# A fused decoder layer on one core: the first expert product taken from scaled rows on chip, and three orders of the mixer rearranged

## The chip, the cores and the metric

One Trainium2 chip, one of its cores. The program is launched once. The metric is the device time in microseconds, the median of the runs shown. In the profile the engines are called PE (TensorE, matrix products), PEld (its weight loads), DVE (VectorE), ACT (ScalarE), POOL (GpSimd) and SP (SyncE, which here only issues DMAs); SPq, ACTq and POOLq are DMA issues on an engine's queue.

## The reference, cut to what matters

One layer over 512 positions of width 1024, all in fp32:

```python
mod = c_act @ ada_w + ada_b                    # six vectors: shift, scale, gate, twice
h = rmsnorm(x, norm_mix_g) * (1 + sc_a) + sh_a
proj = h @ w_in                                # all heads' inputs in one product
o_gla = gla_mixer(...)                         # chunked gated linear attention, 4 heads
o_swa = swa_sink_mixer(...)                    # sliding window attention, 8 heads
x = x + gt_a * (concat(o_gla, o_swa) @ w_out)
h = rmsnorm(x, norm_ffn_g) * (1 + sc_f) + sh_f
y = hier_moe(h, ...)    # top 1 of 4 groups, top 2 of its 8 experts, each (1024 -> 256 -> 1024)
x = x + gt_f * y
return rmsnorm(x, final_norm_g)
```

So each position goes to 2 of 32 experts. An expert has three weights of 1 MB (gate, up, down).

## The kernel before, in words

Every engine runs its own instruction stream, and they meet at semaphores. Positions lie in four blocks of 128 (`b` or `n` is the block).

The mixer stage (up to about 300 us) is written as one list, `MIXER_ORDER`. Each engine walks the same list and does its own part of every entry, so the list sets the order on all engines at once. `proj, ch, b` is the input projection of one column chunk (TensorE L1611, copied out by ScalarE L825). `ada_sum, i` is VectorE's sum for one half of a modulation vector (L1036 to L1046), which reads `ada_w` in halves of 1 MB, three in flight. `mod, i` is the product that spreads this sum over the partitions (L1656, L1660), with a copy by ScalarE (L832 to L836). Products of `proj` and `mod` take turns on two banks, and one waits for the copy of the one before the last (`turn_free`). `_projected(n, ...)` is a block's mixer: decay (`gla_decay`), softmax scaling and transposes of the attention's probabilities (`probs_turn`, VectorE L1190, TensorE L1712), transposes of the linear attention's operands (`gla_operands`), `attn_value`, `gla_scores`, `gla_output`. Then follow `gate_scale` (VectorE L1253, L1255), the transposes `mix_turn` (L1775) and the output projection `out_proj, b, half, ks` (L1789): with `ks` 4 the first four of its eight terms, with 8 the rest, or all eight if the list has no entry with 4. `bias_sum` and `bias` (VectorE L1137 to L1139, TensorE L1820) fold the second shift into the router's bias.

Small vectors are loaded by DMAs on ScalarE's queue (`small_loads`, L777); the router's weights `wr` and biases `br` among them are issued after the copies of `proj, 0, 2` and `proj, 0, 3`. All count on one semaphore, `small_in`, for which `amp` and `decay_logit` wait.

Then comes routing. `norm2` gives each row's factor, `x_turn` (L1802) and `router` (L1815) the logits, VectorE picks two experts per row (from L1292), `count` (L1865) counts places within each expert, `ids` (L1828) collects the row numbers of each expert's tile. `rows, b` scales the block's rows by their factor on ScalarE into `xn` (two buffers) and stores them to `h_rows` in DRAM. An expert's tile has 64 rows, and tiles run in pairs; GpSimd gathers a pair's rows from `h_rows` into `hg` (L701), TensorE transposes them (`turn`, L1879), ScalarE and VectorE scale and shift them into `heT` (L959, L1113).

The first pair isn't gathered. `pick, b` makes a 0/1 selection times the row factor from the row's place (VectorE L1330), and `first, b, i` (L1839) multiplies it with the unscaled rows `xres` as weights, read at a stride of 8 elements, so that selection, scaling and transposition are one product:

```python
rows = xres[:, b, :].rearrange("t (p k) -> t k p", k=KD)
for k in range(4 * i, 4 * i + 4):
    mm = pe.matmul(ps[5 + i][...], rows[:, k, :], picked[:, b, :], start=b == 0 and k % 4 == 0, ...)
```

The expert stage runs 33 tiles. TensorE's loop per tile `n`: gate and up product (L1890, L1891), then, behind the second tile of a pair, `turn` of the next pair, then the down product of tile `n - 1` (L1903), then transposes of tile `n`'s hidden rows (L1896). VectorE multiplies (`product`, L1480) and scales the results (`give`, L1486), GpSimd scatters them to `y_rows` (L706). Weights go through six slots. SyncE loads slots 0 to 3 while the mixer ends. For slots 4 and 5 it waits until all rows are stored (L540). After that it loops over the tiles: it waits for tile `n - 6`'s gate and up product, loads gate and up (L506), waits for its down product, loads down (L514). Slot 5's gate weights lie in the memory that `xn` had.

## Time and profile before

| what | us |
|---|---|
| median of 3 runs | 579.31 (577.73 to 581.16) |
| profiled execution | 580.07 |
| its span, first to last instruction | 578.3 |
| PE busy | 507.7 (88%) |
| DVE busy | 288.2 (50%) |
| ACT busy | 150.0 (26%) |

The rows below are from that one execution. Times count from the first instruction. A busy PE isn't a PE at its peak, as ends of matrix products are modelled. The bracket behind a row of a timeline gives the engine's idle time just before it and whose work ended that idle time. A row of a timeline begins with start and duration; a row of the windows has the stretch and its length, then the busy time of PE, PEld, DVE, ACT and POOL in it (with the number of instructions), the granted clock of TensorE as a share of 2.4 GHz, the busy share of the DMA engines and what they moved in GB/s. A row of the groups has busy time and mean duration in ns.

### The profile page before, as it was taken

The page shows a single profiled execution, that of the slowest core. Times are in us where ns is not written, and L with a number is a line of the kernel's source. Part 1 is how long each engine was busy: PE and PEld are TensorE (multiplying, and loading weights), DVE is VectorE, ACT ScalarE, POOL GpSimd, SP SyncE. Part 2 cuts the span into 40 slices and gives each one's busy share as a digit, 9 for nine tenths or more (in the row PEclk, how much of TensorE's full clock was granted, in tenths as well). Part 3 has the DMA queues.
Part 4 walks back from the last instruction along what each step waited for, and adds up shares of the span by engine and source line. Part 5 has one row for each costly group of instructions (what it writes and reads, how often), then busy time and mean ns, then how long its engine had stood idle before and what let it go on. Part 6 is the DMA issues. An engine that isn't in the chain of part 4 may idle for free.

```text
span 578.3 us, 7283 instructions
## 1 busy us (share of the span) xinstructions
PE 507.7 (88%) x2676; PEld 292.1 (51%) x2676; DVE 288.2 (50%) x716; ACT 150.0 (26%) x372; POOL 77.9 (13%) x127
## 2 busy tenths in 40 slices
PE   0489899979999998999999999999797997777982
PEld 0435474435656655455579555555453553343430
DVE  4597667794747465454564257233031322213285
ACT  2401134334425271122132322222021221111221
POOL 5000000000100000001110422222121222111101
PEclk9999989999999998999999999999798999999997
DMA  8996899732950005791018899999999999999883
GB/s 287 377 347 231 284 348 349 248 116 67 283 233 2 1 1 218 309 368 50 1 73 314 320 420 398 413 415 405 399 415 415 394 414 417 403 372 419 334 322 145
DMA packets 57838, 163.72 MB, mean 283 GB/s; under 512 B 10238, under 2 KB 13839, under 8 KB 50890
## 3 DMA queue, kind: packets, MB, share of 16 engines
q1 hardware_dynamic: 46632, 147.95, 67.2%
q0 software_dynamic: 6048, 12.21, 5.7%
q10 hardware_dynamic: 5122, 3.08, 1.8%
q8 instruction: 22, 0.36, 0.3%
q14 instruction: 14, 0.11, 0.1%
HBM read 154.96 MB, written 16.58 MB: 297 GB/s over the span
## 4 chain that ended last, share of the span: by engine, by line
PE 66%; DMA 17%; SPq 7%; DVE 4%; issue 2%; ACT 1%; ACTq 1%; POOL 1%; POOLq 0%; DVEq 0%
PE ps L1611 21%; PE ps L1890 11%; PE ps L1789 10%; DMA ring<-in_w_up 9%; PE ps L1903 5%; DMA early<-in_w_up 3%; PE ps L1839 3%; DMA xres<-in_x 2%; DMA wide<-y_rows 2%; PE ps L1879 2%; SPq L506 2%; SPq L514 1%; SPq L512 1%; PE ps L1815 1%; SPq L510 1%
## 5 line engine op out<-in xcount | busy, mean ns | idle before, releaser
L1611 PE MATMUL ps<-ring,hreg 128*128 128x512 f32 (+1 forms) x320 | 132.5, 570 | 4.6 <-ACT early L832 2.5
L1611 PEld LDWEIGHTS ps<-ring,hreg 128*128 128x128 f32 x320 | 61.6, 197 | 66.4 <-issue 57.7
L1480 DVE TENSOR_TENSOR turned<-turned,ps 64x256 f32<-64x256 f32 x33 | 13.9, 423 | 131.3 <-ACT turned L964 131.2
L1890 PE MATMUL ps<-ring,proj 128*64 128x256 f32 x288 | 67.6, 389 | 9.7 <-DMA ring<-in_w_up 9.5
L1891 PE MATMUL ps<-ring,proj 128*64 128x256 f32 x288 | 67.6, 389 | 0.0
L1890 PEld LDWEIGHTS ps<-ring,proj 128*64 128x64 f32 x288 | 38.9, 139 | 31.0 <-DMA ring<-in_w_up 10.5
L1039 DVE SCALAR_TENSOR_TENSOR wide<-wide,csil 128x512 f32<-128x512 f32 x72 | 49.1, 745 | 6.3 <-DMA wide<-in_ada_w 6.3
L964 ACT ACTIVATE turned<-ps 64x256 f32<-64x256 f32 x33 | 12.4, 377 | 139.9 <-PE ps L1891 139.9
L706 POOL DMA_INDIRECT y_rows<-proj,hreg x31 | 30.9, 996 | 111.8 <-DVE proj L1486 111.8
L652 POOL TENSOR_TENSOR rstd<-ssq,halfm 128x1 f32<-128x1 f32 (+1 forms) x13 | 10.0, 767 | 228.1 <-DVE ssq L1375 138.1
L1891 PEld LDWEIGHTS ps<-ring,proj 128*64 128x64 f32 x288 | 38.9, 139 | 0.0
L1486 DVE TENSOR_TENSOR proj<-ps,gt_f 128x512 f32<-128x512 f32 x33 | 22.8, 691 | 25.2 <-PE ps L1903 25.2
L1903 PE MATMUL ps<-ring,turned 128*64 128x512 f32 x144 | 34.6, 601 | 0.0
L959 ACT ACTIVATE proj<-ps,fcol 128x128 f32<-128x128 f32 x68 | 25.6, 457 | 20.8 <-PE ps L1879 11.3
L1789 PE MATMUL ps<-wide,proj 128*128 128x512 f32 x64 | 29.3, 600 | 0.0
L1789 PE MATMUL ps<-wide,turned 128*128 128x512 f32 x64 | 28.9, 595 | 0.0
L825 ACT ACTIVATE proj<-ps 128x512 f32<-128x512 f32 (+1 forms) x20 | 11.1, 555 | 60.6 <-PE ps L1611 60.6
L1113 DVE TENSOR_SCALAR proj<-ps,fcol 128x128 f32<-128x128 f32 x68 | 23.2, 404 | 6.6 <-PE ps L1879 3.7
L1890 PE MATMUL ps<-proj 128*64 128x256 f32 x80 | 21.1, 424 | 6.0 <-DMA proj<-in_w_up 6.0
L1890 PE MATMUL ps<-hreg,proj 128*64 128x256 f32 x80 | 18.3, 382 | 6.1 <-DMA early<-in_w_up 6.1
L1891 PE MATMUL ps<-proj 128*64 128x256 f32 x80 | 21.1, 424 | 0.0
L1896 PEld LDWEIGHTS ps<-ident,turned 64*128 64x128 f32 x66 | 6.6, 138 | 27.9 <-DVE turned L1480 15.7
(340 smaller groups left out, 810.8 us busy)
## 6 DMA issues: line engine op xcount, KB each, us to landing
wide<-in_ada_w SPq DMA_DIRECT2D x24, 1024.0 KB, 9.9
ring<-in_w_gate SPq DMA_DIRECT2D x17, 1024.0 KB, 20.5
ring<-in_w_up SPq DMA_DIRECT2D x17, 1024.0 KB, 23.7
ring<-in_w_down SPq DMA_DIRECT2D x17, 1024.0 KB, 23.7
wide<-in_w_down SPq DMA_DIRECT2D x10, 1024.0 KB, 17.4
ring<-in_w_in SPq DMA_DIRECT2D x4, 2048.0 KB, 8.1
proj<-in_w_gate SPq DMA_DIRECT2D x5, 1024.0 KB, 21.3
proj<-in_w_up SPq DMA_DIRECT2D x5, 1024.0 KB, 24.9
```

The costliest lines, as they stand in the source:

```text
L706: pool.indirect_dma_start(out=y_halves, out_offset=bass.IndirectOffsetOnAxis(ap=at, axis=0), in_=src, in_offset=None, bounds_check=last_ha ...
L959: act.activation(heT[i][k], ps[bank][:, (k - 4) * P:(k - 3) * P], ACT.Identity, scale=amp_c[:, k:k + 1], bias=sh_c[:, k:k + 1]).then_inc(e ...
L1039: dve.scalar_tensor_tensor(out=to, in0=w, scalar=csil[:, k:k + 1], in1=to, op0=ALU.mult, op1=ALU.add).then_inc(ada_rows, 1)
L1113: dve.tensor_scalar(heT[i][k], ps[bank][:, k * P:(k + 1) * P], amp_c[:, k:k + 1], sh_c[:, k:k + 1], ALU.mult, ALU.add).then_inc(e_tokens_d ...
L1480: dve.tensor_tensor(eact[u % 2], sg[u % 2], ps[2 + u % 2][TILE:P, 0:F], ALU.mult).then_inc(e_act, 1)
L1486: dve.tensor_tensor(eo[i], ps[4 + n % 2][:, :], gt_fh, ALU.mult).then_inc(e_out, 1)
L1611: mm = pe.matmul(ps[bank_of(st)][:, 0:CW[ch]], hT[:, k, b * P:(b + 1) * P], win_sb[ch][:, k, :], start=k == 0, stop=k == KD - 1)
L1789: mm = pe.matmul(ps[5 + i][:, :], w, wout_sb[:, k, 512 * i:512 * (i + 1)], start=k == 4, stop=k == 3)
L1839: mm = pe.matmul(ps[5 + i][:, (k % 4) * P:(k % 4 + 1) * P], rows[:, k, :], picked[:, b, :], start=b == 0 and k % 4 == 0, stop=b == NB - 1, ...
L1890: pe.matmul(ps[bank][0:TILE, 0:F], hx[k], w_cols(w, 0, k), start=k == 0, stop=k == KD - 1)
L1891: mm = pe.matmul(ps[bank][TILE:P, 0:F], hx[k], w_cols(w, 1, k), start=k == 0, stop=k == KD - 1)
L1903: mm = pe.matmul(ps[bank][i * TILE:(i + 1) * TILE, :], a[:, f, :], wd_cols(w, f, i), start=f == 0, stop=f == FC - 1)
```

## The change

It has four parts.

1. `pick` makes a plain 0/1 selection, and `first` takes as weights the scaled rows `xn`, which `rows` now writes in the order in which the products read them (so `h_rows` and the gathered `hg` have this order too, and `turn` reads them without a stride). `xn` has four buffers, two of them in `proj`'s attention columns, so `rows` waits for no store. SyncE no longer waits for the stored rows ahead of slot 4; of slot 5 the gate weights come last and wait for the last count. The first `give` waits for the stores of blocks 2 and 3, whose buffers it overwrites.
2. In the list `first, 1, *` comes ahead of `ids, 2`, and `places, 3` and `ids, 3` come between `first, 3, 0` and `first, 3, 1`; VectorE makes the gather's row numbers ahead of the first pair's token copies.
3. The first tile's down product and its `give` come ahead of the second pair's `turn`.
4. In the mixer: `mod, 10` moves from behind `proj, 2, 3` to behind `proj, 3, 1`; the first four terms of `out_proj` of block 0 come ahead of `mix_turn, 0`; the router's weights and biases are loaded after `proj, 3, 1` and `proj, 3, 3`, with a semaphore of their own, for which `bias_sum` waits.

```diff
             ([] if last else [("attn_turn", n + 1)]) + [("attn_value", n), ("gla_scores", n)] +
-            ([("gate_scale", 0), ("mix_turn", 0)] if last else [("attn_score", n + 1)]) + [("gla_output", n)] +
+            ([("gate_scale", 0), ("out_proj", 0, 0, 4), ("mix_turn", 0)] if last else [("attn_score", n + 1)]) + [("gla_output", n)] +
             ([] if last else [("attn_exp", n + 1)]))
...
      ("proj", 2, 2), ("mod", 9), ("attn_score", 0), ("attn_exp", 0), ("ada_sum", 10), ("ada_sum", 11),
-     ("proj", 2, 3), ("mod", 10)] +
-
-    _projected(0, ("proj", 3, 0), ("proj", 3, 1), [("mod", 11)]) + _projected(1, ("proj", 3, 2), ("proj", 3, 3)) +
+     ("proj", 2, 3)] +
+
+    _projected(0, ("proj", 3, 0), ("proj", 3, 1), [("mod", 10), ("mod", 11)]) + _projected(1, ("proj", 3, 2), ("proj", 3, 3)) +
     _projected(2, ("proj", 4, 0), ("proj", 4, 1)) + [("gate", 0), ("gate", 1)] +
...
      ("x_turn", 3), ("places", 2), ("pick", 2), ("first", 0, 1), ("rows", 3),
-     ("router", 3), ("ids", 2), ("first", 1, 0), ("first", 1, 1), ("first", 2, 0), ("first", 2, 1),
-     ("count", 3), ("pick", 3), ("first", 3, 0), ("first", 3, 1), ("places", 3), ("ids", 3)]
+     ("router", 3), ("first", 1, 0), ("first", 1, 1), ("ids", 2), ("first", 2, 0), ("first", 2, 1),
+     ("count", 3), ("pick", 3), ("first", 3, 0), ("places", 3), ("ids", 3), ("first", 3, 1)]
 )
...
 X_BANK = [4, 5, 6, 3, 4, 5, 6, 4]
-SMALL = 16 * 9
+SMALL = 16 * 5
 CONSTS = 46
...
             sem(n) for n in ('kept_marked', 'kept_turned', 'kept_ready', 'y_mixed'))
-        first_picked = sem('first_picked')
+        first_picked, router_in = (
+            sem(n) for n in ('first_picked', 'router_in'))
         w_in_v = w_in.rearrange("l (k p) n -> p (l k) n", p=P)
...
-        xn = hreg[:, 0:2 * D].rearrange("p (a d) -> p a d", a=2)
+        xn = [hreg[:, 0:D].rearrange("p (a n) -> p a n", a=2), hreg[:, D:2 * D].rearrange("p (a n) -> p a n", a=2),
+              proj[:, 0:2, CSQ:CSK], proj[:, 2:4, CSQ:CSK]]
         xT = hreg[:, 2 * D:3 * D].rearrange("p (k t) -> p k t", k=KD)
...
             sp.wait_ge(out_proj_done, 2 * NB)
-            sp.wait_ge(x1_done, 2 * NB)
-            sp.wait_ge(xn_ready, NB)
-            for b in range(NB):
-                sp.wait_ge(h_stored[b], 16)
             gates(4, 4)
             downs(4, 4)
-            gates(5, 5)
             downs(5, 5)
+            sp.wait_ge(x1_done, 2 * NB)
+            sp.dma_start(part[5][1], up_v[5]).then_inc(w_sem[5], 16)
+            for b in range(2):
+                sp.wait_ge(h_stored[b], 16)
+            sp.wait_ge(places_ready, NB)
+            sp.dma_start(part[5][0], gate_v[5]).then_inc(w_sem[5], 16)
...
                         few(fcol[:, 2, :], norm_ffn_g.rearrange("l (p k) -> p (l k)", k=KD))
-                    elif after == ("proj", 0, 2):
-                        few(wr[:, :, 0:NG], w_grp.rearrange("l (p k) n -> p (l k) n", k=KD))
-                        few(wr[:, :, NG:], w_exp.rearrange("l (p k) n -> p (l k) n", k=KD))
-                    elif after == ("proj", 0, 3):
-                        few(br[:, 0:NG], b_grp[0:1, :].broadcast_to([P, NG]))
-                        few(br[:, NG:], b_exp[0:1, :].broadcast_to([P, NE]))
+                    elif after == ("proj", 3, 1):
+                        act.dma_start(wr[:, :, 0:NG], w_grp.rearrange("l (p k) n -> p (l k) n", k=KD)).then_inc(router_in, 16)
+                        act.dma_start(wr[:, :, NG:], w_exp.rearrange("l (p k) n -> p (l k) n", k=KD)).then_inc(router_in, 16)
+                    elif after == ("proj", 3, 3):
+                        act.dma_start(br[:, 0:NG], b_grp[0:1, :].broadcast_to([P, NG])).then_inc(router_in, 16)
+                        act.dma_start(br[:, NG:], b_exp[0:1, :].broadcast_to([P, NE])).then_inc(router_in, 16)
                     elif after == ("mod", 5):
...
                     act.wait_ge(rstd2, b + 1)
-                    if b >= 2:
-                        act.wait_ge(h_stored[b - 2], 16)
-                    act.activation(xn[:, b % 2, :], xres[:, b, :], ACT.Identity, scale=rstd[:, 8 + b:9 + b])\
-                        .then_inc(xn_ready, 1)
+                    act.activation(xn[b].rearrange("p a (k q) -> p a k q", k=4),
+                                   xres[:, b, :].rearrange("p (q a k) -> p a k q", a=2, k=4), ACT.Identity,
+                                   scale=rstd[:, 8 + b:9 + b]).then_inc(xn_ready, 1)
                     act.wait_ge(xn_ready, b + 1)
-                    act.dma_start(h_rows[b * P:(b + 1) * P, :], xn[:, b % 2, :]).then_inc(h_stored[b], 16)
+                    act.dma_start(h_rows[b * P:(b + 1) * P, :].rearrange("t (a n) -> t a n", a=2), xn[b])\
+                        .then_inc(h_stored[b], 16)
                 elif kind == "gla_output":
...
                     dve.wait_ge(fill_out, 2 * 16)
+                    dve.wait_ge(router_in, 4 * 16)
                     link(dve.tensor_tensor(wsh, wr[:, :, :], sh_c.unsqueeze(2).broadcast_to([P, KD, NR]), ALU.mult))
...
                         dve.tensor_scalar(picked[:, b, a * TILE:(a + 1) * TILE], qnext[:, :], here[:, a:a + 1],
-                                          rstd[:, 8 + b:9 + b], ALU.is_equal, ALU.mult).then_inc(first_picked, 1)
+                                          None, ALU.is_equal).then_inc(first_picked, 1)
                 elif kind == "places":
...
                         dve.tensor_copy(xrun[:, 2, :], ps[2][:, 0:NE]).then_inc(router_step, 1)
-                        turn(0, 0, 5)
                 elif st == ("ids", NB - 1):
...
                             .then_inc(ids_ready, 1)
+                    turn(0, 0, 5)
                     dve.tensor_scalar(scat_ids, ps[4][:, NE:2 * NE], 2.0, halves[:, 1:2], ALU.mult, ALU.add)\
...
                 dve.wait_ge(e_down, n + 1)
+                if n == 0:
+                    dve.wait_ge(h_stored[2], 16)
+                    dve.wait_ge(h_stored[3], 16)
                 if used:
...
                 product(n, n)
+                if n == 1:
+                    give(0, 0, 0)
                 if n == GROUPS[GROUP[n]][-1] and GROUP[n] + 1 < NP:
                     turn(GROUP[n] + 1, (GROUP[n] + 1) % 2)
-                if n and n not in KEPT:
+                if n > 1 and n not in KEPT:
                     give(n - 1, (n - 1) % OUTS, (n - 1) // OUTS)
...
                         pe.wait_ge(x1_done, 2 * NB - 1 + i)
-                    rows = xres[:, b, :].rearrange("t (p k) -> t k p", k=KD)
+                    pe.wait_ge(xn_ready, b + 1)
                     for k in range(4 * i, 4 * i + 4):
-                        mm = pe.matmul(ps[5 + i][:, (k % 4) * P:(k % 4 + 1) * P], rows[:, k, :], picked[:, b, :],
+                        mm = pe.matmul(ps[5 + i][:, (k % 4) * P:(k % 4 + 1) * P],
+                                       xn[b][:, i, (k % 4) * P:(k % 4 + 1) * P], picked[:, b, :],
                                        start=b == 0 and k % 4 == 0, stop=b == NB - 1, skip_group_check=True)
...
-                        rows = src.rearrange("t (p k) -> t k p", k=KD)[:, k, :]
-                        mm = pe.transpose(ps[i][:, (k % 4) * P:(k % 4 + 1) * P], rows, ident[:, :])
+                        mm = pe.transpose(ps[i][:, (k % 4) * P:(k % 4 + 1) * P], src[:, k * P:(k + 1) * P], ident[:, :])
                 mm.then_inc(done, 1)
...
                 gate_up(2 + n % 2, slot, tokens(g % 2, half), e_gate_up, 0 if half else 4 * g + 1)
+                if n == 1:
+                    down(0)
                 if n == GROUPS[g][-1] and g + 1 < NP:
...
                     add_kept(0, 0)
-                elif n and n != KEPT[0]:
+                elif n > 1 and n != KEPT[0]:
                     down(n - 1)
...
```

## Rows read from the trace of the kernel before

**Rows 1.** Windows, a stretch of the expert stage.

```profile
485.00:500.00 15.00, 10.36 (x74) 5.57 (x76) 3.60 (x8) 2.82 (x8) 3.02 (x3) 1.00 1.02 416
```

**Rows 2.** Timeline of SyncE's DMA issues: start, duration, queue, line, transfer.

```profile
303.86 0.33 SPq L506 DMA_DIRECT2D wide<-in_w_gate  x1
...
321.16 0.33 SPq L506 DMA_DIRECT2D ring<-in_w_gate  x1
...
329.06 0.38 SPq L514 DMA_DIRECT2D ring<-in_w_down  x1
```

**Rows 3.** Timeline of TensorE ahead of the experts.

```profile
72.93 9.29 PE L1611 MATMUL ps<-ring,hreg 128*128 128x272 f32 x32 [2.50 <-ACT early L832]
...
83.16 3.93 PE L1611 MATMUL ps<-ring,hreg 128*128 128x272 f32 x16
...
122.57 1.10 PE L1660 MATMUL ps<-wide,ones 128*128 128x512 f32 x2 [3.05 <-DVE wide L1046]
...
225.94 0.63 PE L1775 MATMUL ps<-ident,proj 128*128 128x128 f32 x4 [2.75 <-DVE proj L1255]
...
236.71 0.31 PE L1820 MATMUL ps<-spare,ones 128*128 128x36 f32 x2
```

**Rows 4.** Windows of one us each, columns as in the first group.

```profile
74.00:75.00 1.00, 1.00 (x3) 0.74 (x3) 1.00 (x4) 0.99 (x5) 0.00 (x0) 0.50 0.78 136
122.00:123.00 1.00, 0.43 (x1) 0.30 (x2) 1.00 (x3) 0.00 (x0) 0.00 (x0) 1.00 0.87 336
228.00:229.00 1.00, 1.00 (x7) 1.00 (x7) 0.00 (x0) 0.00 (x0) 0.00 (x0) 0.50 0.00 0
```

**Rows 5.** Timeline of all engines, 62 to 76 us.

```profile
62.58 2.06 ACTq L777 DMA_DIRECT2D wr<-in_w_exp  x1
...
65.35 6.20 ACTq L777 DMA_DIRECT2D br<-in_b_grp  x1
...
69.89 2.74 DVE L1039 SCALAR_TENSOR_TENSOR wide<-wide,csil 128x512 f32<-128x512 f32 x4 [4.42 <-DMA wide<-in_ada_w]
```

**Rows 6.** Timeline of VectorE in the mixer, 128 to 236 us.

```profile
130.13 1.29 DVE L1190 TENSOR_TENSOR ring<-ring,sm 128x512 f32<-128x512 f32 x2
...
235.28 0.66 DVE L1138 TENSOR_REDUCE spare<-spare 128x36 f32<-128x288 f32 x1
```

**Rows 7.** Chain that ended last: start, duration, engine, line, instructions.

```profile
131.73 0.93 PE ps L1712 x8
...
301.30 1.71 PE ps L1815 x16
...
303.48 7.67 PE ps L1839 x32
...
326.06 1.09 PE ps L1879 x8
```

**Rows 8.** Weight loads by line and shape: busy us, mean ns, idle before.

```profile
L1839 PEld LDWEIGHTS ps<-turned,xres 128*128 128x128 f32 x64 | 15.5, 334 | 0.0
...
L1849 PEld LDWEIGHTS ps<-proj,ring 128*128 128x128 f32 x32 | 5.5, 214 | 1.0 <-issue 1.0
```

**Rows 9.** Timeline of all engines, 300 to 318 us.

```profile
303.04 0.26 DVE L1292 SCALAR_TENSOR_TENSOR lg<-ps,rstd,br 128x36 f32<-128x36 f32 x1 [1.55 <-PE ps L1815]
...
312.00 0.16 DVE L1327 SCALAR_TENSOR_TENSOR spot<-ps,hreg 128x2 f32<-128x2 f32 x1 [4.67 <-PE ps L1865]
...
316.90 1.51 ACT L959 ACTIVATE proj<-ps,fcol 128x128 f32<-128x128 f32 x4 [9.57 <-PE ps L1839]
```

**Rows 10.** Groups of VectorE by line and shape: busy us, mean ns.

```profile
L1120 DVE TENSOR_REDUCE fcol<-spare 128x8 f32<-128x512 f32 x2 | 2.1, 1074 | 0.1
```

**Rows 11.** DMA issues: line's transfer, queue, count, size, median us to landing.

```profile
proj<-in_w_up SPq DMA_DIRECT2D x5, 1024.0 KB, 24.9
...
h_rows<-hreg ACTq DMA_DIRECT2D x4, 512.0 KB, 3.3
```

**Rows 12.** Timeline of GpSimd at the first gathers.

```profile
319.52 1.05 POOL L701 DMA_INDIRECT hreg<-h_rows,hreg  x1 [16.07 <-DVE hreg L1362]
```

## The prediction

> **What bounds the kernel now.** I read the 40 slices first, then the chain of waits, then the timelines of each engine around the edited steps, and windows where DMA and clock matter. The reader is to see two regimes. The expert stage is bound by DMA: in a stretch of it the DMA engines are busy for 1.02 of their time at 416 GB/s, while TensorE works 10.36 of 15 us [rows 1]. There SyncE reloads a weight slot when its tile's products are done, so the stream hangs on the first tile: slot 0's gate and up are asked for at 321.16, when the first gate/up product ends, and its down part at 329.06, when the first down product ends [rows 2]. What comes earlier there moves the whole stream, and with it the end. Ahead of it (up to about 317 us) TensorE sets the pace, with three waits of 2.50, 3.05 and 2.75 us [rows 3]. After the first and third the granted clock is 0.50 (1.2 GHz) for some us, after the second it stays at 1.00 [rows 4].
>
> The sum is made against the profiled execution, 580.07 us (span 578.3 and 1.8 around it). The median of the runs shown is 579.31, 0.76 lower.
>
> **Router weights loaded later.** The 2.50 us wait at 70.4 is for ScalarE's copy of the gate row, and ScalarE was held by issues: w_exp took 2.06 us and b_grp 6.20 [rows 5]. Without them that copy runs at about 66 and the wait goes. The half clock goes with it: the 32 products after it took 9.29 us, where 16 of the same take 3.93 and so 32 take 7.7 [rows 3], another 1.6. Together 4.1. What is late next: the adaLN sums of VectorE. TensorE would reach the shift row's sum (mod 9) 4.1 earlier; VectorE must follow. It had waited 4.42 us for an ada_w half at 69.89, in the stretch in which the small router descriptors ran [rows 5]; if that half comes some 2 us sooner, nothing is lost; if it doesn't, I let half go. I take 4.1 (2.1 to 4.4, which is the same with a little more clock).
>
> The issues now stand behind the copies of proj(3,1) and proj(3,3). Behind them on ScalarE wait the copies of mods 10 and 11 and of the turned queries, and for these TensorE waits in gla_scores. At their old durations 0 to 8.3 us could be held, most of it b_grp, which before came right behind the two larger loads; now two projections and a block's attention lie between. w_exp alone is 2.06, and attn_value covers part of that: I take a loss of 1.3 (0 to 6).
>
> **mod 10 moved behind proj(3,1).** The 3.05 us wait goes, but TensorE next needs probs_turn(0), and VectorE scales these probabilities only after both sums, two halves from 130.13 to 131.42 [rows 6], with no gap since mod 9. In the old order TensorE came to it at 131.73 [rows 7], so little was spare. Now it comes there 4.15 earlier (3.05 and the 1.10 of the mod itself), at 127.6 by the old clock, and waits 3.2 us for the first half: the wait moves. It gains some 0.7 on the old pace and later pays the mod's 1.1, which the wait had hidden: a loss of 0.4 (a loss of 2.0 if the clock falls after it, a gain of 0.7 if the mod finds cover).
>
> **out_proj(0,0,4) ahead of mix_turn(0).** Eight products fill the 2.75 us wait at 223.2. Next is the bias product, at 236.71 before [rows 3]. It needs VectorE's sum, which ended at 235.94 [rows 6] and starts from gla_output, perhaps 0.7 earlier when that runs at full clock. So at most 0.8 + 0.7 = 1.5 is to be had and a new wait of some 3 us stands at the bias. Two of three such waits were followed by half clock [rows 4]; one such fall costs about 1.9 here. Between 1.5 and a loss of 0.4 I take a gain of 1.0.
>
> The mixer in sum: 4.1 - 1.3 - 0.4 + 1.0 = 3.4 us.
>
> **First product from scaled rows.** It has 64 instructions. Their weight loads take 334 ns on average, against 214 for contiguous 128x128 fp32 weights (half-clock ones included) [rows 8]. 32 of them take 7.67 us, 0.240 each; the router's 16 with contiguous weights 1.71, 0.107 each [rows 7]. I take 0.11 for the new ones (0.107 to 0.14): a group of eight goes from 1.95 to 0.9.
> Followed through: two groups precede router(3), so its logits come 1.9 earlier; VectorE got them at 303.04 and was through at 307.33, where its 4.67 us wait for the places begins [rows 9]. Now that is 305.4. TensorE meanwhile does four groups and ids(2), 4.1 us from 301.0, and meets it; the count follows, and pick(3), at 312.00 before, starts near 306.0. first(3,0) ends at 307.7, ids(3) waits for the marks (1.6 us after the pick starts) and ends at 308.2, first(3,1) at 309.1. Both engines' token copies started at 316.90 [rows 9]: gain 7.7 (5.5 at 0.14 and with some slip; 8.6 at most, all the instructions' saving). ids(3) between the halves costs nothing, as its wait falls under first(3,0).
>
> The rows' permuted copy makes ScalarE read at a stride of 8; VectorE's reduction of that stride takes 1.07 us for 512 elements [rows 10], so 1024 may take 2.15 (today's time is the lower end). Cost nothing: ScalarE is idle for 9.57 us before the token copies [rows 9]. The Trainium skill (SBUF — State Buffer, Door 1: The DMA port swizzle) says that SBUF is served in 16-byte lines and that a stride beyond four fp32 pays at each access. It speaks against this copy, and by it the sum would stay where it is, as the copy has that cover; without cover the last copy alone would cost at most its 2.15 us.
>
> **Loads of slots 4 and 5.** SyncE no longer waits for the stored rows: they start at about 296 instead of 303.86 [rows 2]. At 416 GB/s six of 1.05 MB took until about 319 then, just ahead of 321.16. Now five of six go at 296 to 309 and the last at 306, as the count ends, again just ahead of the first reload at 313.5. So this only keeps pace; by itself it is worth nothing, and without it up to 7.7 would be lost.
>
> **First down product ahead of the turn.** It takes the turn's 1.09 us [rows 7] off the way to the first down reload. The tokens of the second pair then have no product above their copies, which costs TensorE some 0.4, but DMA is the bound. I take 0.5 (0 to 1.1). The waits put into the first give are long over.
>
> **Sum:** 3.4 + 7.7 + 0.5 = 11.6 from 580.07 is 568.5; against the median some 0.5 to 0.8 less, so I say 568.0.
>
> **Rivals.**
> *The mixer's waits only move.* ScalarE held by b_grp and both new waits followed by half clock: 4.1 - 5 - 2.0 + 0.4 is about -2.5; total gain 5.7, 574.0. For it: the DMA engines are busy with w_out and the y_rows fill at that time. Against: those two small loads have 26 us.
> *The products stay at 0.24 a piece,* as if the weights' stride were not the cause. Then only 3.4 + 0.5 is left: 576. Against it stand two kinds of rows with like shapes [rows 7, 8]; for it, that no row shows these very weights contiguous.
> *The stored rows come late, slower than before.* Weight loads now run from 296, so the last store, issued near 301, meets a full queue. The stores landed after 3.3 us; a load deep in the queue after 24.9 [rows 11]. GpSimd gathers only after all stores. Its first gather was issued at 319.52 [rows 12] and turned at 326.06 [rows 7], 6.5 later. At 24.9 the store lands at 326, the gather is issued at 327 and turned at 333.5, 7.5 later than before; the second down reload waits for this, and less the mixer's 3.4 the kernel ends some 4 later, 584. It turns to a loss when the store takes over 21 us, and costs nothing below some 10. Against: the store is in another queue, with 0.5 MB. The Trainium skill (DMA: Bandwidth & Descriptors, Queues, rings and completion order) says that a DMA engine takes turns between queues packet by packet; by that rule the store would land in a few us and this rival fall away; no row before shows a store beside a full weight queue.
> *All ends good:* 4.4 - 0.5 + 0.5 + 1.5 = 5.9 in the mixer, with 8.6 and 1.1 it is 15.6, 564.5.
>
> **How the numbers follow.** Forecast as summed, 565.5 to 571: 0.55. Waits only move: 0.18. Products stay: 0.06. Late store: 0.05. All good: 0.16. Range 563 to 575: it leaves out the late store, most of "products stay" and a few per cent below. A measurement of this kernel can tell about 0.5% (2.9 us) from no change: faster needs below 576.4. The forecast, the moved waits and the good end are faster, and so is half of "products stay": 0.92. Same 0.04, slower 0.04.
>
> **What would show it.** Right: no wait at 70 and clock 1.00 at 74; w_exp and b_grp issues under 3 us; TensorE's waits now at probs_turn(0) and bias; 32 products of the first tile in about 3.6 us; token copies some 11 us earlier than 316.90, and the first slot 0 reload by as much; DMA share about 1.0 from there to the last load. Wrong: weight loads of these products still above 300 ns; GpSimd's first gather waiting for a store; the DMA busy share under 1.0 for several us after the first reload; an issue of over 3 us on ScalarE.

## The result

| | median us | runs | lowest to highest |
|---|---|---|---|
| kernel before | 579.76 | 20 | 576.77 to 583.77 |
| changed kernel | 574.58 | 20 | 569.75 to 579.57 |

The ratio is 0.9899 with a 95% interval of 0.9876 to 0.9922: 5.9 us faster (4.5 to 7.2). The ratio leaves out two slow runs of the changed kernel, so it gives a little more than the difference of the medians, 5.2. The forecast was 568.0, 11.6 faster in its sum; the direction held and the range, 563 to 575, just held the time, but the gain is half of what was summed. The profiled execution of the changed kernel took 570.92 (span 569.2), 3.7 below its median, so one profile alone overstates the gain: 9.2 against before's 580.07. What repeats had to be told from what belongs to one execution, and for that the traces of all runs are read stage by stage.

**The mixer after the change.** Timeline of TensorE in the changed kernel (start, duration, line, operation, count, and in brackets the wait ahead of it and what ended it), to be held against [rows 3]:

```profile
68.33 7.50 PE L1620 MATMUL ps<-ring,hreg 128*128 128x272 f32 x32
77.88 1.08 PE L1665 MATMUL ps<-wide,ones 128*64 128x512 f32 x4 [2.06 <-DVE wide L1049]
...
126.61 1.26 PE L1721 MATMUL ps<-ident,ring 128*128 128x128 f32 x8 [3.28 <-DVE ring L1194]
...
231.50 0.64 PE L1829 MATMUL ps<-spare,ones 128*128 128x36 f32 x2 [2.92 <-DVE spare L1142]
231.95 1.09 PE L1784 MATMUL ps<-ident,proj 128*128 128x128 f32 x4
232.84 5.95 PE L1798 MATMUL ps<-wide,proj 128*128 128x512 f32 x8
```

The three waits of before are gone, and there are three new ones: at mod 7 (2.06), at the first block's turned probabilities (3.28) and at the router's bias product (2.92). The prediction had named the second and third. Each is ended by VectorE. Behind the last, out_proj's eight products take 5.95 us instead of 3.60. The windows of the same stretches (start and end, length, busy time of TensorE, its weight loads, VectorE, ScalarE and GpSimd, granted clock, DMA share, GB/s; compare [rows 4]):

```profile
80.00:84.00 4.00, 4.00 (x19) 3.10 (x18) 2.21 (x4) 0.40 (x1) 0.79 (x2) 1.00 1.05 387
...
128.00:132.00 4.00, 4.00 (x10) 1.71 (x9) 2.08 (x5) 0.29 (x1) 0.00 (x0) 1.00 0.00 0
...
232.00:236.00 4.00, 4.00 (x9) 2.19 (x10) 1.81 (x4) 0.72 (x2) 0.00 (x0) 0.50 0.99 409
```

In this execution the clock stayed at 1.00 (2.4 GHz) behind the first two new waits and fell to 0.50 (1.2 GHz) behind the third.

The chain of waits (start, duration, what) says why mod 7 is late:

```profile
57.41 10.03 DMA wide<-in_ada_w
67.44 0.03 issue
67.46 2.14 DVE wide L1042 x4
```

The ada_w half takes 10.03 us to land, with no router descriptors beside it.

**The products and the token copies.** Weight loads of the first product by shape (busy us, mean ns), then timelines of TensorE and of ScalarE, against [rows 7 to 9]:

```profile
L1848 PEld LDWEIGHTS ps<-turned,hreg 128*128 128x128 f32 x32 | 3.8, 192 | 0.0
```
```profile
294.23 1.14 PE L1848 MATMUL ps<-turned,hreg 128*128 128x128 f32 x8
...
301.25 2.00 PE L1848 MATMUL ps<-turned,proj 128*128 128x128 f32 x16
...
307.87 0.40 PE L1899 MATMUL ps<-ring,proj 128*64 128x256 f32 x1 [0.60 <-DVE proj L1116]
```
```profile
269.14 2.13 ACT L938 ACTIVATE hreg<-xres,rstd 128x1024 f32<-128x1024 f32 x1
...
307.31 1.50 ACT L962 ACTIVATE proj<-ps,fcol 128x128 f32<-128x128 f32 x4 [3.64 <-PE ps L1848]
```

A weight load takes 192 ns instead of 334, 16 products 2.00. From the first of them to the first gate/up product it is 307.87 - 294.23 = 13.64 us; before it was 317.45 - 296.37 = 21.08. The permuted copy of the rows takes ScalarE 2.13 instead of 1.13. The Trainium skill (SBUF — State Buffer, Door 1: The DMA port swizzle) says that a stride beyond four fp32 pays at each access, and this agrees. ScalarE's wait ahead of the token copies, 3.64, shows the cover.

**The loads and the gather.** SyncE's issues against [rows 2], the last store and the first gather on the chain, and GpSimd's timeline against [rows 12]:

```profile
293.83 0.33 SPq L508 DMA_DIRECT2D wide<-in_w_gate  x1
...
311.57 0.33 SPq L508 DMA_DIRECT2D ring<-in_w_gate  x1
...
318.23 0.38 SPq L516 DMA_DIRECT2D ring<-in_w_down  x1
...
326.28 0.38 SPq L516 DMA_DIRECT2D ring<-in_w_down  x1
```
```profile
299.20 10.78 DMA h_rows<-proj
...
311.09 8.03 DMA hreg<-h_rows,hreg
```
```profile
311.09 1.05 POOL L704 DMA_INDIRECT hreg<-h_rows,hreg  x1 [10.51 <-issue]
```

The first reload is issued 9.6 us earlier, as the token copies are. But the last store of the rows took 10.78 us to land, the gather waited for it, and the second pair is turned at 319.16, only 6.9 earlier than before (326.06).

Why the store is late can be read from the DMA queues (packets, MB, share of 16 engines; q1 is SyncE's, q10 ScalarE's), first from 299 to 303 us, then from 305 to 307:

```profile
q1 hardware_dynamic: 323, 1.57, 100.9%
```
```profile
q1 hardware_dynamic: 130, 0.52, 65.2%
q10 hardware_dynamic: 128, 0.26, 34.1%
```

In the first four us none of its packets ran. Later the two queues ran packet for packet, but one of the store has 2 KB and one of the loads 4 KB there, so the store got a third of the DMA engines' time.

### The profile page after: what moved, and what is told of

It reads as the page before. It is cut to its first block, busy times and chain, and to the rows that moved or that the text cites. A ratio compares the mean times of both kernels' runs of the same rounds, so it can differ in the third digit from the quotient of the medians.

```text
span 569.2 us, 7288 instructions
## 1 busy us (share of the span) xinstructions
PE 498.1 (88%) x2676; PEld 281.2 (49%) x2676; DVE 287.6 (51%) x716; ACT 154.0 (27%) x372; POOL 77.8 (14%) x127
## 4 chain that ended last, share of the span: by engine, by line
PE 56%; DMA 15%; SPq 12%; DVE 10%; issue 4%; ACT 2%; POOL 1%; DVEq 0%; POOLq 0%; ACTq 0%
PE ps L1620 15%; PE ps L1899 11%; PE ps L1798 9%; PE ps L1912 5%; SPq L508 5%; DMA ring<-in_w_up 4%; DMA early<-in_w_up 3%; DVE wide L1042 3%; SPq L512 2%; DMA xres<-in_x 2%; DMA h_rows<-proj 2%; DMA wide<-in_ada_w 2%; PE ps L1888 2%; SPq L516 1%; DMA hreg<-h_rows,hreg 1%
## 5 line engine op out<-in xcount | busy, mean ns | idle before, releaser
L1620 PE MATMUL ps<-ring,hreg 128*128 128x512 f32 (+1 forms) x320 | 129.5, 560 | 2.1 <-DVE hreg L1071 2.1
L1620 PEld LDWEIGHTS ps<-ring,hreg 128*128 128x128 f32 x320 | 60.2, 192 | 62.4 <-issue 57.9
L1899 PE MATMUL ps<-ring,proj 128*64 128x256 f32 x288 | 70.3, 400 | 9.8 <-DMA ring<-in_w_up 8.9
L1900 PE MATMUL ps<-ring,proj 128*64 128x256 f32 x288 | 70.4, 400 | 0.0
L1899 PEld LDWEIGHTS ps<-ring,proj 128*64 128x64 f32 x288 | 40.2, 144 | 32.3 <-DMA ring<-in_w_up 9.7
L1900 PEld LDWEIGHTS ps<-ring,proj 128*64 128x64 f32 x288 | 40.2, 144 | 0.0
L1798 PE MATMUL ps<-wide,proj 128*128 128x512 f32 x64 | 31.2, 634 | 0.0
L1899 PE MATMUL ps<-proj 128*64 128x256 f32 x80 | 20.0, 408 | 5.1 <-DMA proj<-in_w_up 5.1
L1900 PE MATMUL ps<-proj 128*64 128x256 f32 x80 | 20.0, 408 | 0.0
```

Of the source, the lines that this page charges most:

```text
L1620: mm = pe.matmul(ps[bank_of(st)][:, 0:CW[ch]], hT[:, k, b * P:(b + 1) * P], win_sb[ch][:, k, :], start=k == 0, stop=k == KD - 1)
L1798: mm = pe.matmul(ps[5 + i][:, :], w, wout_sb[:, k, 512 * i:512 * (i + 1)], start=k == 4, stop=k == 3)
L1899: pe.matmul(ps[bank][0:TILE, 0:F], hx[k], w_cols(w, 0, k), start=k == 0, stop=k == KD - 1)
L1900: mm = pe.matmul(ps[bank][TILE:P, 0:F], hx[k], w_cols(w, 1, k), start=k == 0, stop=k == KD - 1)
```

## The experiments

Stages are read from TensorE's timeline: A from the adaLN column product that starts at 44.73 before (16 records; the expectation of the fifth run calls it x8) to the first block's turned queries; B on to the second gla_decay; then 52.43 us in every run; D from the last gla_decay to the first product; E on to the first gate/up product; F from there to the end of the span. Each number is the difference of two start times of one profiled execution, except F, which runs to the end. What lies ahead of A holds no edit and differs by up to 2.2 us between executions.

| kernel | A | B | D | E | F | median us | ratio to before |
|---|---|---|---|---|---|---|---|
| before | 58.05 | 52.93 | 88.23 | 21.08 | 260.85 | 579.76 | 1 |
| changed | 55.72 | 53.49 | 89.80 | 13.64 | 261.33 | 574.58 | 0.9899 |
| 1 changed again | 59.56 | 56.13 | 88.52 | 13.64 | 261.10 | 575.74 | 0.9914 [0.9880, 0.9949] |
| 2 mixer only | 58.99 | 55.94 | 88.52 | 21.20 | 259.99 | 582.07 | 1.0033 [1.0003, 1.0063] |
| 3 no mixer | 58.61 | 52.93 | 88.20 | 13.65 | 260.95 | 573.59 | 0.9896 [0.9846, 0.9945] |
| 4 two loads, then store | 59.08 | 56.08 | 88.52 | 13.64 | 263.23 | 575.85 | 0.9915 [0.9881, 0.9949] |
| 5 router only | 59.59 | 55.07 | 88.22 | 21.27 | 260.53 | 580.06 | 0.9988 [0.9969, 1.0007] |
| 6 mod 10 only | 57.97 | 54.87 | 89.19 | 21.09 | 262.02 | 582.03 | 1.0012 [0.9984, 1.0039] |
| 7 out_proj only | 58.39 | 54.63 | 89.98 | 21.28 | 259.29 | 580.44 | 0.9997 [0.9972, 1.0022] |
| 8 three steps moved | 53.40 | 53.45 | 85.85 | 13.64 | 260.05 | 568.00 | 0.9797 [0.9763, 0.9832] |
| 9 sum 11 late | 55.62 | 49.87 | 88.50 | 13.64 | 263.21 | 568.27 | 0.9803 [0.9758, 0.9848] |
| 10 down product back | 56.29 | 55.18 | 88.51 | 13.65 | 266.60 | 579.32 | 0.9977 [0.9948, 1.0006] |
| 11 stores first | 56.07 | 55.92 | 88.52 | 13.64 | 266.25 | 578.99 | 0.9977 [0.9945, 1.0009] |
| 12 five steps moved | 53.41 | 49.86 | 83.69 | 13.64 | 260.66 | 559.99 | 0.9654 [0.9620, 0.9687] |

The runs came in three groups of four, the first on one chip and the others on another; before's medians there were 580.05, 580.73 and 580.71. F differs by up to 3.2 between profiles of kernels with the same end, so smaller differences of F show nothing by themselves.

**1. The changed kernel again.** No edit.

> The changed kernel itself once more, nothing edited, beside the others of this group on one chip. Expected by every theory: about 1.0% faster than the kernel before (ratio 0.987 to 0.993). Its trace tells what belongs to the change and what to one execution. Theory (the mixer's waits only moved, the products gained as forecast, the last store is late): the first product of slot 0 again some 9.5 us behind the start of the first product from scaled rows less 1.1 for the turn, first gather again waiting for the last store (8 to 12 us after its issue), a wait of 2 to 4 us at the router's bias product. If the granted clock of 0.50 after that wait was chance, it is 1.00 in this profile and out_proj's eight products after it take 3.6 us instead of 5.95.

Its mixer is 5 us longer than before's at the same start, and its clock falls behind all three new waits. Timeline and windows, as above:

```profile
80.59 1.97 PE L1665 MATMUL ps<-wide,ones 128*64 128x512 f32 x4 [2.84 <-DVE wide L1049]
...
132.38 1.97 PE L1721 MATMUL ps<-ident,ring 128*128 128x128 f32 x8 [3.29 <-DVE ring L1194]
134.15 9.01 PE L1620 MATMUL ps<-ring,hreg 128*128 128x512 f32 x16
...
239.91 0.41 PE L1829 MATMUL ps<-spare,ones 128*128 128x36 f32 x2 [2.92 <-DVE spare L1142]
```
```profile
80.00:84.00 4.00, 3.41 (x7) 1.50 (x8) 0.44 (x1) 0.60 (x1) 0.00 (x0) 0.51 1.05 387
84.00:88.00 4.00, 4.00 (x13) 3.09 (x12) 3.17 (x6) 0.00 (x0) 0.00 (x0) 0.63 1.05 386
132.00:136.00 4.00, 3.62 (x11) 2.59 (x12) 3.36 (x8) 0.77 (x2) 0.00 (x0) 0.50 0.02 4
```

The wait at the turned probabilities is 3.29 here and 3.28 above; the projection behind it, in part at half clock, takes 9.01 instead of 7.03. So the waits belong to the change and the clock behind them to the execution.

**2 and 3. The mixer's edits alone, and everything but them.** The second run is the kernel before with these lines (and the semaphore of the router's loads), the third the changed kernel without them (and with the router's four loads back behind proj(0,2) and proj(0,3)):

```diff
-            ([("gate_scale", 0), ("mix_turn", 0)] if last ...
+            ([("gate_scale", 0), ("out_proj", 0, 0, 4), ("mix_turn", 0)] if last ...
-     ("proj", 2, 3), ("mod", 10)] +
+     ("proj", 2, 3)] +
-    _projected(0, ("proj", 3, 0), ("proj", 3, 1), [("mod", 11)]) + ...
+    _projected(0, ("proj", 3, 0), ("proj", 3, 1), [("mod", 10), ("mod", 11)]) + ...
-                    elif after == ("proj", 0, 2):
+                    elif after == ("proj", 3, 1):
-                    elif after == ("proj", 0, 3):
+                    elif after == ("proj", 3, 3):
```

> The kernel before with the mixer's three edits alone (router weights loaded later, mod 10 behind proj(3,1), out_proj(0,0,4) ahead of mix_turn(0)); products, stored rows, loads and the down product as before. Theory (each removed wait comes back further down: mod 7, the turned probabilities of pair 0, the bias product): 0 us, between 1 faster and 1.5 slower, ratio 0.998 to 1.003. Rival, the prediction's term: 3.4 us faster, ratio 0.994.

> The changed kernel without the mixer's three edits: first product from scaled rows, loads of slots 4 and 5 and first down product as in the changed kernel. Theory: the same time as the changed kernel within 1 us, ratio to the kernel before 0.988 to 0.991. Rival, the prediction's terms: 3.4 us slower than the changed kernel, 8.2 us faster than before (ratio 0.986) if the other terms hold, or 0.996 if the mixer's 3.4 are part of the 5.9 that were measured.

The mixer's edits alone make the kernel 1.9 us slower (0.2 to 3.7), a little beyond the theory's range; without them the rest has the whole gain, 6.0 (3.2 to 8.9). The third run's 573.59 is 2.15 below the changed kernel of its group, within the noise of both. The prediction's gain of 3.4 is excluded by the second run.

**4. Two loads, then the stores.** On SyncE:

```diff
             gates(4, 4)
+            for b in range(NB):
+                sp.wait_ge(h_stored[b], 16)
             downs(4, 4)
             downs(5, 5)
             sp.wait_ge(x1_done, 2 * NB)
             sp.dma_start(part[5][1], up_v[5]).then_inc(w_sem[5], 16)
-            for b in range(2):
-                sp.wait_ge(h_stored[b], 16)
```

> The changed kernel with one move on SyncE: only the two gate and up loads of slot 4 go ahead, the other four loads of slots 4 and 5 wait for all four stored rows. Theory (the last store is slow because it meets a full queue of weights, and GpSimd's first gather and with it the second pair's tokens wait for it): the last store lands within 3 to 6 us of its issue instead of 10.8, the second pair's turn comes 4 to 6 us earlier, and the kernel is 1 to 2 us faster than the changed one. Rival (the four loads that now start some 6 us later cost the stream what the store gains): same time within 0.5 us, with a lower DMA busy share at 302 to 312 us. By the Trainium skill (DMA: Bandwidth & Descriptors, Queues, rings and completion order), a DMA engine takes turns between queues, and the store would not land sooner for it.

The last store was issued at 305.31, and the loads behind it at 309.65, so it landed in at most 4.3, as expected. The gather is issued 0.15 us ahead of the first gate/up product instead of 3.22 behind it, but the second pair is turned only 2.2 us sooner behind that product than in the first run, where 4 to 6 were expected. The median did not move, as the rival said; that the four held loads cost what the store gains is its explanation and not shown apart.

**5, 6 and 7. Each edit of the mixer alone, on the kernel before.** Each is its own lines of the diff above.

> The kernel before with one edit: router weights loaded later. Theory (the wait at 70 goes, but the ada_w half that mod 7 needs lands at about 70 all the same, so TensorE waits 2 to 3.7 us at mod 7): the stretch from the ones x8 product at 44.7 to the first block's turned queries at 102.8, 58.05 us before, takes 59.0 to 59.6 when the granted clock is 0.50 after the new wait, 55.7 when it stays at 1.00; the rest as before; time between 2 faster and 1.5 slower. Rival, the prediction's term: that stretch takes about 54, and the kernel is 4 faster (2.1 to 4.4).

> The kernel before with one edit: mod 10 behind proj(3,1). Theory (VectorE's second adaLN sum stands ahead of the probabilities, so the wait only moves to the turned probabilities, 3.3 us): the stretch from the first block's turned queries at 102.78 to the second gla_decay at 155.71, 52.93 us before, takes 53.5 when the granted clock stays at 1.00 behind the new wait and 56.1 when it is 0.50 there; time 0.5 to 3.2 slower. Rival, the prediction's term: 0.4 slower, up to 0.7 faster where the mod finds cover.

> The kernel before with one edit: out_proj(0,0,4) ahead of mix_turn(0). Theory (the wait moves to the router's bias product, 2.9 us, and the half clock with it): the stretch from the last gla_decay at 208.14 to the first product of slot 0 at 296.37, 88.23 us before, takes 88.5 to 89.8; time 0.3 to 1.6 slower. Rival, the prediction's term: 1.0 faster (0.4 slower to 1.5 faster).

None of the three can be told from no change by its median. The wait came back each time where the theory had it: 3.06 at mod 7, 3.29 at the turned probabilities, 2.92 at the bias. But B is 55.07 in the fifth and 54.63 in the seventh run with the old order; in the fifth the clock is 0.60 behind the old 3.05 wait too. That it stayed at 1.00 in [rows 4] belongs to that execution.

**8 and 9. The late producer moved.** The eighth run moves three steps of the changed kernel's order, the ninth only adaLN sum 11:

```diff
-     ("proj", 1, 2), ("mod", 7), ("ada_sum", 8), ("proj", 1, 3), ("rope",), ...
+     ("proj", 1, 2), ("proj", 1, 3), ("mod", 7), ("ada_sum", 8), ("rope",), ...
-     ... ("ada_sum", 10), ("ada_sum", 11),
+     ... ("ada_sum", 10),
-    return ([first, ("gla_decay", n), ("probs_turn", n), second, ...
+    return ([first, ("gla_decay", n), ("probs_turn", n)] + ([("ada_sum", 11)] if n == 0 else []) + [second, ...
-    [("bias_sum",), ("out_proj", 0, 0, 8), ("bias",), ("mix_turn", 1), ("out_proj", 0, 1, 8), ...
+    [("bias_sum",), ("out_proj", 0, 0, 8), ("mix_turn", 1), ("out_proj", 0, 1, 8), ("bias",), ...
```

> The changed kernel with three steps moved so that the moved waits find cover too: mod 7 behind proj(1,3), VectorE's adaLN sum 11 behind the first block's turned probabilities, the router's bias product behind out_proj(0,1,8). Theory (each edit of the mixer failed because what ended last was VectorE's or a load's result further down, and not the wait that it removed): no wait of over 1 us on TensorE at mod 7, at the turned probabilities or at the bias, granted clock 1.00 at 80 to 90 and at 130 to 143. Against the changed kernel in the same group (stretches of 59.6, 56.1 and 88.5 us) these become about 54, 50 and 86, together 14 us; at least 8 us of it are left if one of them meets another wait. Time 562 to 568, ratio to the kernel before 0.968 to 0.98. Rival (VectorE's whole chain is the bound there, and a wait comes back at the operands of the linear attention or at the first routed block): less than 3 us faster than the changed kernel.

> The changed kernel with one step moved: VectorE's adaLN sum 11 behind the first block's turned probabilities. Theory (that sum, 6.2 us on VectorE, is what moved mod 10's wait to the turned probabilities): no wait there, granted clock 1.00 behind it, the stretch from the first block's turned queries to the second gla_decay 50 us instead of 56.1 (53.5 where the clock had stayed at 1.00), and the kernel 3 to 6 us faster than the changed one, about 571. Rival (ScalarE's held issues or the operands of the linear attention end last there): 53 us or more, and less than 2 us faster.

The ninth run is the cleanest test of B, and at the upper end of what was expected, 5.6 to 6.4 faster than the changed kernel by the ratios: VectorE's second sum, 6.2 us long, had stood between the scores and the scaled probabilities. In its timeline TensorE goes straight through:

```profile
122.40 0.59 PE L1742 MATMUL ps<-ring,u 128*128 128x256 f32 x2
...
123.63 1.07 PE L1721 MATMUL ps<-ident,ring 128*128 128x128 f32 x8
124.53 7.03 PE L1620 MATMUL ps<-ring,hreg 128*128 128x512 f32 x16
131.40 1.98 PE L1669 MATMUL ps<-wide,ones 128*128 128x512 f32 x4
```

B falls to 49.87. The eighth run reached its A and D (53.40, 85.85), but not B; at 568.00 it is at the edge of what the theory gave, far from the rival's, and no better than the ninth. Two new waits stand in it:

```profile
101.91 7.13 PE L1620 MATMUL ps<-ring,hreg 128*128 128x512 f32 x16 [3.32 <-ACT proj L828]
...
229.88 0.63 PE L1784 MATMUL ps<-ident,proj 128*128 128x128 f32 x4 [1.97 <-DVE proj L1259]
```

**10 and 11. The first down product, and the loads of slots 4 and 5.** The tenth run puts down(0) and its give behind the second pair's turn again; the eleventh makes SyncE wait for all stored rows ahead of these loads:

```diff
-                if n == 1:
-                    down(0)
                 if n == GROUPS[g][-1] and g + 1 < NP:
                     turn(g + 1, (g + 1) % 2, g // 2 + 1)
-                elif n > 1 and n != KEPT[0]:
+                elif n and n != KEPT[0]:
                     down(n - 1)
```
```diff
+            for b in range(NB):
+                sp.wait_ge(h_stored[b], 16)
             gates(4, 4)
             downs(4, 4)
...
-            for b in range(2):
-                sp.wait_ge(h_stored[b], 16)
```

> The changed kernel with the first down product behind the second pair's turn again. Theory (the second pair's tokens wait for the late store in any case): the first down reload comes as late as the second pair's turn lets it, 5 to 8 us later than the changed kernel's, and the kernel is 1 to 3 us slower than the changed one. Rival, the prediction's term: 0.5 slower (0 to 1.1), the turn's own 1.09.

> The changed kernel, but SyncE waits for all four stored rows before any load of slots 4 and 5, as the kernel before did. The prediction's case for this part: without the earlier loads up to 7.7 would be lost; the loads start near 303 by the changed kernel's clock instead of 294 and fill DMA until about 318, the first reload at 311.6 is queued behind them. Theory: 4 to 6 us slower than the changed kernel (two of six loads held back cost nothing, four cost about 2, all six reach into the stream). Rival: within 2 of the changed kernel, if the stores' earlier landing gives it back. [...]

Both lose most of the gain. In the tenth run F is 266.60, 5.5 more than in the first run and 3.4 above the longest profile of a kernel with the changed one's end; the median is 3.6 above the first run's and 4.7 above the changed kernel's, more than the theory's 1 to 3 and far more than the rival's 0.5. Its timelines of TensorE and SyncE, and the store on its chain:

```profile
321.13 1.97 PE L1886 MATMUL ps<-ident,hreg 128*128 128x128 f32 x8 [3.53 <-DMA hreg<-h_rows,hreg]
```
```profile
312.70 0.33 SPq L508 DMA_DIRECT2D ring<-in_w_gate  x1
...
326.75 0.38 SPq L516 DMA_DIRECT2D ring<-in_w_down  x1
```
```profile
300.33 11.29 DMA h_rows<-proj
```

TensorE waits 3.53 at the turn for the gathered rows, and the first down reload comes 14.05 us behind the first gate reload. In the changed kernel it is 6.66 (318.23 - 311.57), before 7.90 (329.06 - 321.16). In the eleventh run the rows land early, but six loads start at 305.66, and the first reload is issued at 314.66 behind them: F is 266.25, the median 3.2 to 4.4 above the changed kernel's.

**12. Two more steps moved,** on the eighth run's kernel:

```diff
-     ... ("mod", 7), ("ada_sum", 8), ("rope",), ("decay_logit",), ("amp",), ("log_sigmoid",)] +
+     ... ("mod", 7), ("rope",), ("decay_logit",), ("amp",), ("log_sigmoid",), ("ada_sum", 8)] +
-     ... ("out_proj", 0, 0, 8), ("mix_turn", 1), ("out_proj", 0, 1, 8), ("bias",), ("gate_scale", 2),
+     ... ("out_proj", 0, 0, 8), ("out_proj", 0, 1, 8), ("mix_turn", 1), ("bias",), ("gate_scale", 2),
```

> The kernel with the three steps moved (568.0), and two more that its profile names: adaLN sum 8 behind the log-sigmoid (TensorE waits 3.32 at 101.91 for ScalarE, which stands at the log-sigmoid), and mix_turn(1) behind out_proj(0,1,8) (TensorE waits 1.97 at 229.88 for the scaled gate). Theory: both waits go, 3 to 5 us faster than that kernel, 563 to 565, ratio to the kernel before 0.971 to 0.975. Rival: the waits move again (to mod 9's shift row, and to the turned columns of block 1) and the time stays within 1.5 of 568.

Better than expected: 559.99, 3.5% below the kernel before and 2.5% below the changed one. B falls to 49.86 with it as well. Its windows where the waits had stood:

```profile
76.00:80.00 4.00, 4.00 (x19) 3.29 (x19) 3.48 (x6) 0.40 (x1) 0.00 (x0) 1.00 1.05 403
...
128.00:132.00 4.00, 4.00 (x11) 1.53 (x10) 3.72 (x7) 0.80 (x2) 0.00 (x0) 1.00 0.02 1
...
230.00:234.00 4.00, 4.00 (x15) 2.13 (x14) 2.87 (x6) 1.45 (x4) 0.00 (x0) 1.00 1.02 422
```

## Why the prediction was wrong

**The failed step is the mixer's sum,** 4.1 - 1.3 - 0.4 + 1.0 = 3.4. Over all profiles with and without each edit (A: eight against four; B: seven against four; D: eight against four; left out where the eighth, ninth and twelfth run move a step of that stage), the means are 57.62 against 58.26, 55.37 against 53.89 and 88.86 against 88.46. That is a gain of 0.6 from the later router loads, a loss of 1.5 from mod 10, a loss of 0.4 from out_proj: together a loss of 1.2. Against before's one profile, single executions lie between a gain of 0.2 (the changed kernel's) and a loss of 5.0 (the first run's). The medians of the second run say a loss of 1.9. So 3.4 was 4.6 to 5.3 too much, most of the miss of 5.7 (11.6 - 5.9).

Much of this is the clock. A is 55.6 to 56.3 in the four profiles with the later router loads in which it stayed at 1.00 behind mod 7, and 59.0 to 59.6 in the four in which it fell; without the edit it is 58.0 to 58.6, with a fall behind the old wait each time. B without a fall is 53.49 with mod 10 moved and 52.93 without (two profiles); with a fall it is 54.9 to 56.1 and 54.6 to 55.1. So with the clock at 1.00 the later router loads gain 2.3, near their lower bound, and mod 10 loses 0.6, near the 0.4 that was said; with the 0.4 of out_proj that would leave a gain of 1.3, and half clock at the new places turned it into a loss.

- *Router weights, 4.1.* The wait at 70 went with its half clock, as said. The condition that was left half open, that the ada_w half comes some 2 us sooner without the router's descriptors, did not hold: VectorE went on with it at 69.89 before and at 67.46, 70.16 and 68.98 in the changed kernel, the first run and the second. Counted from the start of A, that is 25.16 and then 24.67, 25.44 and 26.25. So VectorE's sum was late next, and the wait and often the half clock stood at mod 7. The lower bound, 2.1, was not low enough, as it held no clock fall at the new place.
- *ScalarE's hold, 1.3.* It cost nothing to speak of: in the changed kernel the four issues take 0.66, 0.68, 0.34 and 0.45 us there.
- *mod 10, 0.4.* The wait came back at 3.28 where 3.2 was said, so the mechanism was right; the clock behind it fell in six of seven profiles, and 1.5 lies within the end given for that, 2.0. The run with sum 11 moved shows that VectorE's sum is the cause.
- *out_proj ahead, 1.0.* The wait stood at the bias, with half clock behind it in every profile that was read there. The loss is 0.4, the lower end given.

**The first product, 7.7:** right in its mechanism and size. E is shorter by 21.08 - 13.64 = 7.44 in every run with the edit, also without the mixer's edits.

**First down product 0.5, stored rows late "costs nothing below some 10":** priced apart, though both go through the turn. The store took 10.78 us, just past that bound, and GpSimd's first gather waited for it, one of the signs named for being wrong. With the down product behind the turn, the first down reload waits, through the gather and the turn, for the store too, and the median is 3.6 to 4.7 higher (10): 0.5 held only the turn's own 1.09. With it ahead, F is 261.22 on average (six profiles) against 260.54 (five with the old products), a loss of 0.7 instead of a gain of 0.5, within the spread of either. What the late store alone costs is not shown, as no run has it early beside early loads. The sum of the two terms for the end, 7.7 + 0.5 = 8.2, came to 7.44 - 0.7 = 6.7. With the mixer's loss of 1.2 that is 5.5, and 5.9 were measured. The turns packet by packet that the Trainium skill (DMA: Bandwidth & Descriptors, Queues, rings and completion order) states are in the trace, 130 packets and 128 from 305 to 307. That by them the store would land in a few us, or no sooner without loads ahead of it (expected of the fourth run), does not follow: it took 10.78 to 11.29 with five loads issued ahead of it, as none of its packets ran at first and each carried half of what one of the loads' did, and at most 4.3 with two. Why none ran at first is open.

**Loads of slots 4 and 5, "keeps pace":** right in that F is no shorter with them, and holding all six makes the median 3.2 to 4.4 higher, where up to 7.7 was said. But these early loads also made the last store late (4, 11).

**The rivals.** "The mixer's waits only move" gave 574.0 and got 574.58; its loss in the mixer, 2.5, is near the measured 1.2 to 1.9, but with mod 7 in place of the hold by b_grp, so the nearness is in part luck. Its last term, + 0.4, has the wrong sign by the text above it (a loss of 0.4 with the clock fallen at the bias); put right, the loss is 3.3 and the time 574.8. It had 0.18 and should have been the forecast: that a new wait stood behind two of the three edits was already worked out in the text. That one of three old waits kept its clock was read from one execution [rows 4].

Open is what decides whether the clock falls behind a wait of 2 to 3.7 us. At mod 7 it stayed behind the four shorter waits (1.95 to 2.64) and fell behind the four longer ones (2.84 to 3.72), but elsewhere it stayed behind 3.05 [rows 3] and 3.28, so the length alone does not decide it.

## What to carry to other kernels

A wait goes when what ends last is brought forward, or when the work put ahead of it reaches past that end; less than that only moves it. Here the mixer's three edits were worth nothing until VectorE's sums and the small products were moved, and then the kernel was 14 us faster. No run moves these without the three edits, so how much of the 14 us needs them is not shown. Before a wait is credited, follow the result that the next instruction needs and ask when it is ready; if the stall only slides, count it in full, and with it the clock that may fall behind it. Where two edits touch one path, price them together: the early down product was summed at 0.5 on its own, and beside the late store it was worth some 4 us.

## What the runs showed of the hardware

- A small store in ScalarE's queue depends on the loads in SyncE's: 512 KB landed in at most 3.4 us with no weight load issued ahead of it (302.28 to 305.66, eleventh run), 4.3 with two, 10.78 to 11.29 with five. Once its packets ran, they took turns one for one with the loads' (128 to 130 in two us of the changed kernel).
- Contiguous 128x128 fp32 weights load in 192 ns, those with a stride of 8 in 334 [rows 8].
- ScalarE's copy of 128x1024 fp32 takes 2.13 us when its input has a stride of 8 elements, and 1.13 when both sides are contiguous.
- One and the same wait of TensorE, 3.28 to 3.29 us, was followed by a granted clock of 1.00 in one execution and 0.50 in another; there the projection of 16 products behind it, in part at 0.50, took 9.01 us instead of 7.03.
